# State-space block: first convolution tap from the bank, last gate slot after the first segment sums, last product inside a query slot

### What is the reference?

```python
xbc  = silu(causal_depthwise_conv(x @ W_xbc, conv_w, conv_b))   # 4 taps, 1536 features
xs, B, C = split(xbc)                                           # 16 heads of 64; 2 groups of 128 states
dt   = softplus(x @ W_dt + dt_bias);  a = -exp(a_log) * dt
# chunks of 128 tokens, so two of them
E    = exp(segsum(a))                                           # 128 x 128 for each head and chunk
Y    = (E * (C @ B.T)) @ (xs * dt)                              # within a chunk
Y   += exp(cumsum(a)) * (C @ state_of_the_chunk_before)         # from the state, second chunk only
Y   += d_skip * xs
y    = rms_norm(Y * silu(x @ W_z), ssm_norm_w)                  # z: the gate
```

### Which lines change?

Four moves. (1) The first tap and the bias of the convolution are made by ScalarE from the bank, ahead of its copy to CX, in place of VectorE from CX. (2) VectorE's softplus steps are cut in two parts, behind the slots 1 and 2. (3) TensorE sums the segments of units 0 and 1 ahead of the last z slot in place of behind it; ScalarE and VectorE take the decays of these units and the chunk scaling xce there too; the last z slot is first copied and gets its Silu in place after the last unit's exponential. ScalarE's w_hi of the second q slot, which goes with the last z slot, moves behind the second exponential. (4) The last unit's product is issued inside the first q slot, between its two halves of 24 matmuls (the argument between of gemm_a).

```diff
@@ -679,8 +679,26 @@
                 if b == 1:
                     z_slot(1)
             z_slot(2)
-            z_slot(3)
             pe.wait_ge(q("ssm.xt"), 4)
+
+            def segments(u):
+                pe.wait_ge(q("ssm.as"), u + 1)
+                if u >= 2:
+                    pe.wait_ge(q("ssm.e"), u - 1)
+                for k in range(4):
+                    last = mm(T[u % 2][:, k * P:(k + 1) * P], AS[u % 2][:, k, :], U[:], start=True, stop=True)
+                last.then_inc(q("ssm.seg"), 1)
+
+            def within_chunk(v):
+                c, g, hq = v // 4, v // 2 % 2, v % 2
+                pe.wait_ge(q("ssm.sc"), v + 1)
+                if v >= 4 and hq == 0:
+                    pe.wait_ge(q("ssm.yo"), v // 2 - 1)
+                for k in range(4):
+                    h = 8 * g + 4 * hq + k
+                    last = mm(O[g][:, (4 * hq + k) * HD:(4 * hq + k + 1) * HD], E[v % 2][:, k, :],
+                              xc[:, c, h * HD:(h + 1) * HD], start=True, stop=True)
+                last.then_inc(q("ssm.ydiag"), 1)
 
             def chunk_states():
 
@@ -698,33 +716,21 @@
                     mm(L[g][:, :], XB[:, 10 + g, P:2 * P], STt[:, g, :], start=True, stop=True).then_inc(q("ssm.off"), 1)
 
 
-            for u in range(9):
-                if u < 8:
-                    pe.wait_ge(q("ssm.as"), u + 1)
-                    if u >= 2:
-                        pe.wait_ge(q("ssm.e"), u - 1)
-                    for k in range(4):
-                        last = mm(T[u % 2][:, k * P:(k + 1) * P], AS[u % 2][:, k, :], U[:], start=True, stop=True)
-                    last.then_inc(q("ssm.seg"), 1)
-                if u >= 1:
-                    v = u - 1
-                    c, g, hq = v // 4, v // 2 % 2, v % 2
-                    pe.wait_ge(q("ssm.sc"), v + 1)
-                    if v >= 4 and hq == 0:
-                        pe.wait_ge(q("ssm.yo"), v // 2 - 1)
-                    for k in range(4):
-                        h = 8 * g + 4 * hq + k
-                        last = mm(O[g][:, (4 * hq + k) * HD:(4 * hq + k + 1) * HD], E[v % 2][:, k, :],
-                                  xc[:, c, h * HD:(h + 1) * HD], start=True, stop=True)
-                    last.then_inc(q("ssm.ydiag"), 1)
-                if u == 2:
+            segments(0)
+            segments(1)
+            z_slot(3)
+            for v in range(7):
+                within_chunk(v)
+                if v + 2 < 8:
+                    segments(v + 2)
+                if v == 1:
                     chunk_states()
-                if u == 4:
+                if v == 3:
                     from_states()
 
 
             for slot in range(4):
-                gemm_a(st["q"], slot, st["q"].j0 + slot, x_hi, x_lo)
+                gemm_a(st["q"], slot, st["q"].j0 + slot, x_hi, x_lo, between=(lambda: within_chunk(7)) if slot == 0 else None)
             transposes("ssmt", Y, lambda half: pe.wait_ge(q("ssmt.y"), nth("ssmt.y", 1)))
             for slot in range(4):
                 gemm_a(st["k"], slot, st["k"].j0 + slot, x_hi, x_lo)
@@ -1165,6 +1171,9 @@
                 splits_to(s.n0 + slot + AHEAD)
                 result(s, slot)
                 f0 = 2 * xbc_slot(slot)
+                for ft in (f0, f0 + 1):
+                    act_(XB[:, ft, :], G[(s.j0 + slot) % 2][:, (ft - f0) * S:(ft - f0 + 1) * S], ACT.Identity,
+                         bias=pc("conv_b", ft), scale=pc("conv_w", 36 + ft))
                 act_(CX[:, f0:f0 + 2, 3:3 + S], tiles2(G[(s.j0 + slot) % 2]), ACT.Copy)\
                     .then_inc(s_ev[(s.j0 + slot) % 2], 1)
                 if slot:
@@ -1188,20 +1197,27 @@
                 if b == 1:
                     z_silu(1)
             z_silu(2)
-            z_silu(3)
             act.wait_ge(q("ssm.cs"), 1)
             act_(dend[:], L[1][:, 0:H], ACT.Exp).then_inc(q("ssm.ex"), 1)
             act_(dout[:], L[1][:, H:2 * H], ACT.Exp).then_inc(q("ssm.ex"), 1)
             act_(cum[:], L[1][0:H, P:3 * P], ACT.Copy).then_inc(q("fox.sum"), 1)
+            last_z = Zs[:, :, 768:1024]
             for u in range(8):
                 act.wait_ge(q("ssm.seg"), u + 1)
                 if u >= 2:
                     act.wait_ge(q("ssm.ydiag"), u - 1)
                 act_(E[u % 2][:], T[u % 2][:, :].rearrange("p (k c) -> p k c", k=4), ACT.Exp).then_inc(q("ssm.e"), 1)
+                if u == 1:
+                    z = st["z"]
+                    splits_to(z.n0 + 3 + AHEAD)
+                    result(z, 3)
+                    act_(last_z, tiles2(G[(z.j0 + 3) % 2]), ACT.Copy).then_inc(s_ev[(z.j0 + 3) % 2], 1)
                 if u == 3:
                     for g in range(2):
                         act.wait_ge(q("ssm.state"), g + 1)
                         act_(STt[:, g, :], G[g][:, :], ACT.Copy).then_inc(q("ssm.st"), 1)
+            taken(act, st["z"].j0 + 3)
+            act_(last_z, last_z, ACT.Silu).then_inc(q("ssm.z"), 1)
             row_squares("ssmt", Y, xce[:])
 
 
@@ -1723,7 +1739,7 @@
                 .then_inc(s_ev[s.j0 % 2], 1)
             taken(dve, s.j0)
             v.tensor_scalar(tok["v"][:, :, 16:32], tok["v"][:, :, 16:32], -1.0, None, ALU.mult).then_inc(q("ssm.v"), 1)
-            def steps_and_gates():
+            def steps_begun():
                 dve.wait_ge(q("ssm.exp"), 2)
 
                 own(v.tensor_scalar(tok["den"][:], tok["e"][:], 2.0, None, ALU.add))
@@ -1731,7 +1747,12 @@
                 own(v.tensor_tensor(tok["y"][:], tok["y"][:], tok["e"][:], ALU.mult))
                 own(v.tensor_tensor(tok["y2"][:], tok["y"][:], tok["y"][:], ALU.mult))
                 own(v.tensor_scalar(tok["poly"][:], tok["y2"][:], 2.0 / 17, 2.0 / 15, ALU.mult, ALU.add))
-                for k in (13, 11, 9, 7, 5, 3, 1):
+                for k in (13, 11, 9):
+                    own(v.tensor_tensor(tok["poly"][:], tok["poly"][:], tok["y2"][:], ALU.mult))
+                    own(v.tensor_scalar(tok["poly"][:], tok["poly"][:], 2.0 / k, None, ALU.add))
+
+            def steps_and_gates():
+                for k in (7, 5, 3, 1):
                     own(v.tensor_tensor(tok["poly"][:], tok["poly"][:], tok["y2"][:], ALU.mult))
                     own(v.tensor_scalar(tok["poly"][:], tok["poly"][:], 2.0 / k, None, ALU.add))
                 own(v.tensor_tensor(tok["poly"][:], tok["poly"][:], tok["y"][:], ALU.mult))
@@ -1746,8 +1767,6 @@
                 splits_to(s.n0 + slot + AHEAD)
                 taken(dve, s.j0 + slot)
                 for ft in (2 * xbc_slot(slot), 2 * xbc_slot(slot) + 1):
-                    own(v.tensor_scalar(XB[:, ft, :], CX[:, ft, 3:3 + S], pc("conv_w", 36 + ft), pc("conv_b", ft),
-                                        ALU.mult, ALU.add))
                     for k in (2, 1, 0):
                         last = v.scalar_tensor_tensor(XB[:, ft, :], CX[:, ft, k:k + S], pc("conv_w", 12 * k + ft),
                                                       XB[:, ft, :], ALU.mult, ALU.add)
@@ -1755,6 +1774,8 @@
                             own(last)
                     last.then_inc(q("ssm.cv"), 1)
                 if slot == 1:
+                    steps_begun()
+                if slot == 2:
                     steps_and_gates()
 
 
@@ -1768,15 +1789,17 @@
                 dve.wait_ge(q("ssm.xt"), b + 1)
                 own(v.tensor_tensor(h8(xc[:, t, fh * 512:(fh + 1) * 512]), h8(XsT[:, t, fh * 512:(fh + 1) * 512]),
                                     heads8(dt_t[:, t, 8 * fh:8 * fh + 8]), ALU.mult))
-            dve.wait_ge(q("ssm.ex"), 2)
-            v.tensor_tensor(xce[:].rearrange("p (h d) -> p h d", h=H), xc[:, 0, :].rearrange("p (h d) -> p h d", h=H),
-                            bc(dend[:].unsqueeze(2), [P, H, HD]), ALU.mult).then_inc(q("ssm.xce"), 1)
             dve.wait_ge(q("ssm.cbm"), 1)
             for u in range(9):
                 if u < 8:
                     dve.wait_ge(q("ssm.e"), u + 1)
                     v.tensor_tensor(E[u % 2][:], E[u % 2][:], bc(CB[:, u // 2, :].unsqueeze(1), [P, 4, P]), ALU.mult)\
                         .then_inc(q("ssm.sc"), 1)
+                if u == 1:
+                    dve.wait_ge(q("ssm.ex"), 2)
+                    v.tensor_tensor(xce[:].rearrange("p (h d) -> p h d", h=H),
+                                    xc[:, 0, :].rearrange("p (h d) -> p h d", h=H),
+                                    bc(dend[:].unsqueeze(2), [P, H, HD]), ALU.mult).then_inc(q("ssm.xce"), 1)
                 if u and u % 2 == 0:
                     c, g = divmod(u // 2 - 1, 2)
                     cols = slice(g * 512, (g + 1) * 512)
@@ -1791,6 +1814,7 @@
                         dve.wait_ge(q("ssm.yo"), u // 2)
                         own(v.tensor_tensor(Y[:, c, cols], Y[:, c, cols], tmp, ALU.add))
             dve.wait_ge(q("ssm.yo"), 4)
+            dve.wait_ge(q("ssm.z"), 1)
             v.tensor_tensor(Y[:], Y[:], Zs[:], ALU.mult).then_inc(q("ssmt.in"), 1)
             row_scale("ssmt", Y)
```

### Where does the old version spend its time?

One profiled execution on the slowest core, in us unless ns is written; L12 is line 12 of the kernel. 1 busy time (PEld: TensorE's weight loads), 2 busy tenths in 40 slices (PEclk: granted clock), 3 DMA queues, 4 the chain that ended last, 5 costly groups with the idle time before them and its releaser, 6 DMA issues.

```text
span 1676.4 us, 31664 instructions
## 1 busy us (share of the span) xinstructions
PE 1606.0 (96%) x12992; PEld 1574.9 (94%) x12992; DVE 1066.1 (64%) x1572; ACT 826.6 (49%) x1180; POOL 169.6 (10%) x223
## 2 busy tenths in 40 slices
PE   4898999999999999999999999999998999999998
PEld 4898999999999999999999999999998889999998
DVE  7686777787546666565656556655555676566554
ACT  5344546765545444564544444444455545454442
POOL 2002120400012600020100000000100011010000
PEclk9999999999999999999999999999998999999999
DMA  9553691555543544562554465545644014245443
GB/s 372 205 185 118 228 354 72 201 209 185 191 176 126 208 177 162 182 232 96 180 177 177 164 211 178 184 159 186 211 154 166 37 51 156 101 178 191 170 167 118
DMA packets 44837, 293.14 MB, mean 175 GB/s; under 512 B 5168, under 2 KB 6464, under 8 KB 15168
## 3 DMA queue, kind: packets, MB, share of 16 engines
q1 hardware_dynamic: 40896, 265.49, 44.3%
q0 software_dynamic: 3840, 26.23, 4.1%
HBM read 288.02 MB, written 3.67 MB: 174 GB/s over the span
## 4 chain that ended last, share of the span: by engine, by line
PE 77%; DVE 13%; ACT 7%; DMA 2%; issue 1%; DVEq 0%; POOL 0%; SPq 0%; ACTq 0%
PE G L437 23%; PE G L439 23%; PE G L438 23%; DVE w_lo L1493 5%; ACT w_hi L995 3%; PE O L627 3%; DVE XB L1752 1%; DVE mod_w L1460 1%; PE L L957 1%; PE T L613 1%; PE L L849 1%; DVE X L1619 1%; ACT x_hi L1072 1%; DMA raw<-w_wouta 1%; DMA raw<-w_f1in 1%
## 5 line engine op out<-in xcount | busy, mean ns | idle before, releaser
L1493 DVE TENSOR_TENSOR w_lo<-raw,w_hi 128x2048 fp32r<-128x2048 f32 (+1 forms) x257 | 541.0, 2108 | 228.8 <-ACT w_hi L995 228.6
L437 PE MATMUL G<-x_hi,w_hi 128*128 128x256 f32 x2176 | 623.1, 286 | 11.2 <-DVE w_lo L1493 9.3
L438 PE MATMUL G<-x_lo,w_hi 128*128 128x256 f32 x2176 | 619.0, 284 | 0.0
L439 PE MATMUL G<-x_hi,w_lo 128*128 128x256 f32 x2176 | 618.8, 284 | 0.0
L995 ACT ACTIVATE w_hi<-raw 128x2048 fp32r<-128x2048 f32 (+1 forms) x261 | 459.7, 1764 | 143.2 <-DMA raw<-w_ffout 38.4
L437 PEld LDWEIGHTS G<-x_hi,w_hi 128*128 128x128 f32 x2176 | 420.0, 193 | 15.3 <-DVE w_lo L1493 11.4
L438 PEld LDWEIGHTS G<-x_lo,w_hi 128*128 128x128 f32 x2176 | 420.0, 193 | 0.1
L439 PEld LDWEIGHTS G<-x_hi,w_lo 128*128 128x128 f32 x2176 | 419.9, 193 | 0.0
L437 PE MATMUL G<-hid_hi,w_hi 128*128 128x256 f32 x1280 | 363.0, 284 | 1.7 <-DVE hid_lo L1525 1.6
L439 PE MATMUL G<-hid_hi,w_lo 128*128 128x256 f32 x1280 | 359.0, 281 | 0.0
L438 PE MATMUL G<-hid_lo,w_hi 128*128 128x256 f32 x1280 | 359.0, 280 | 0.0
(11 more groups left out here) (393 smaller groups left out, 1815.4 us busy)
## 6 DMA issues: line engine op xcount, KB each, us to landing
raw<-w_f1in SPq DMA_DIRECT2D x44, 1024.0 KB, 4.8
raw<-w_f2in SPq DMA_DIRECT2D x44, 1024.0 KB, 4.8
raw<-w_f1out SPq DMA_DIRECT2D x32, 704.0 KB, 4.0
raw<-w_f2out SPq DMA_DIRECT2D x32, 704.0 KB, 4.0
raw<-w_ffin SPq DMA_DIRECT2D x16, 1024.0 KB, 4.9
raw<-w_ffout SPq DMA_DIRECT2D x16, 1024.0 KB, 4.8
mod_x<-w_ada POOLq DMA_DIRECT2D x12, 1024.0 KB, 8.5
raw<-w_xk SPq DMA_DIRECT2D x8, 1024.0 KB, 6.3
```

Source lines behind the costliest of these rows:

```text
L437: mm(out, l_hi, r_hi, start=start, stop=False)
L438: mm(out, l_hi, r_lo, start=False, stop=False)
L439: return mm(out, l_lo, r_hi, start=False, stop=stop)
L1493: v.tensor_tensor(w_lo[b][:, 0:s.size], raw[b][:, 0:s.size], w_hi[b][:, 0:s.size].bitcast(F32), ALU.subtract).then_inc(s_lo, 1)
```

### How long did it take before?

| what | value |
|---|---|
| time, median of 3 (lowest, highest) | 1676.74 us (1672.93, 1677.93) |
| the profiled execution: its time, its span | 1678.11 us, 1676.4 us |
| busy: TensorE, VectorE, ScalarE, GpSimd | 96%, 64%, 49%, 10% |
| chain that ended last: TensorE, VectorE, ScalarE, DMA | 77%, 13%, 7%, 2% |
| lines of the chain: L437 to L439 (slots), L1493 (w_lo), L1752 (taps) | 23% each, 5%, 1% |
| TensorE busy from 86 to 133 us, 133 to 157 us, 157 to 176 us, 176 to 190 us | 43.10, 20.58, 17.70, 13.02 us |
| VectorE busy in the same four stretches | 40.72, 16.27, 9.16, 8.94 us |

### Did it help?

The edit hardly moved the run time (-0.21%).

The changed kernel takes 1674.69 us, median of 12 (1672.05 to 1678.52), beside 1678.74 us for the kernel before, median of 12: a ratio of 0.9979, 95% interval 0.9969 to 0.9989, or 3.5 us less by the ratio. In a second set of 12 it was again 0.9979 (0.9967 to 0.9992). The ratios leave out single slow executions at a low granted clock (1749.83 us at 0.84 of the changed kernel and 2219.59 us at 0.65 of the kernel before, both in the second set).

The account below looks back on a forecast made before the run. VectorE was taken to bound the convolution, with TensorE waiting on other engines. Tiles 3.4 us earlier, first product 4.9, last product's end 3.4; with the clock loss moved, 3.4 to 3.7 us remain: 1673.0 us, range 1669.0 to 1676.5.

Parts of the forecast that it names:

- VectorE's unbroken run: Convolution: VectorE runs without a gap from 91.9 to 133 us; last tiles and second gate slot expected 3.4 us earlier.
- The saving: Convolution: twelve first-tap passes of 0.34 to 0.36 us leave VectorE, about 4.3 us of its unbroken run.
- The delay: Convolution: two ScalarE passes of about 0.4 us stand ahead of the first slot's copy and give 0.7 us back.
- TensorE waits 3.9 us in the convolution for weight splits: Convolution: TensorE, fed by VectorE, waits 3.9 us in all for its weight splits, and for the last convolved tiles.
- 2.96 us wait ahead of the first product: Units: about 1.4 us of this wait for decay products stays; the first product starts 4.9 us earlier than 157.07.
- the last product comes late: First query slot: last product 2.9 us of matmuls later, less a 1.2 us wait; its end about 3.4 us earlier.
- The serial tail of 12.5 us: Last product's end to third query slot: gating, squares, root, scale, split untouched, 12.5 us; TensorE idles some 4 us, not 1.
- The slow clock: Units: about 1.6 us lost at granted clock 0.91 should vanish and come back behind the third query slot's longer wait.

### Why was the prediction right, and where its steps were off?

The kernel was forecast 3.7 us faster, 1673.0 us, with 1669.0 to 1676.5 us as the range; it measured 1674.69 us, 3.5 us faster than the kernel before beside it, which itself measured 1678.74 us and not the 1676.74 us that the forecast started from. The main cause is the convolution: with the first tap and the softplus steps changed alone, and all orders as before, the kernel took 1675.07 us beside 1680.18 us (ratio 0.9974, interval 0.9959 to 0.9988), as much as the whole change; with the new orders alone it took 1679.72 us (0.9998, 0.9986 to 1.0011). That the gain is the first tap's and not the softplus steps' is read from the traces and has no run of its own: the steps fill VectorE for 6.0 us in one piece as in two. The forecast had this shape too: 3.4 us from the convolution, more in the units, and the more given back in the tail.

- **VectorE's unbroken run bounds the convolution, and twelve passes less end it earlier.** The mechanism is right, both of its terms were too small, and the errors cancel in part. The last convolved tiles were forecast 3.4 us earlier; counted from a transfer issued at the end of the first xbc slot, the transposes that wait for them came 3.7 us earlier (131.13 less 92.97, beside 133.52 less 91.64). The saving was taken as 4.3 us and was 5.2: VectorE's run from the first tap to the end of the last went from 41.1 us without a wait to 36.5 us with a wait of 0.59. In a slot without GpSimd beside it the taps fill 2.87 us in place of 3.77 (from their start to that of the next work), which is 0.45 us for each pass that went, where 0.36 had been counted. The delay was taken as 0.7 us and was 1.5: two ScalarE passes ahead of the first copy took 0.92 us from the first's start to the copy's (92.55 to 93.47), which brought VectorE's first tap 0.90 us later, and at the second slot VectorE waited another 0.59 us for the copy, which the forecast had at nothing:

```profile
99.85 2.96 DVE L1771 SCALAR_TENSOR_TENSOR XB<-CX,par,XB 128x256 f32<-128x256 f32 x6 [0.59 <-ACT CX L1177]
```

The Trainium skill ("ScalarE: Activation LUTs", section "What ACT_TABLE_LOAD costs") gives 186 ns plus 0.833 ns for each element of a row, 93 ns for each operand read by pointer, and an overlap of 93 ns back to back; by that, an estimate, two passes of 256 with two pointers each come to 0.98 us. The trace's 0.92 us is near it.
- **TensorE waits 3.9 us in the convolution for weight splits.** Misread: 0.98 of the 3.9 us is the wait at the third query slot, behind the units; 2.87 us lie in the convolution. The sum did not use it.
- **About 1.4 us of the 2.96 us wait ahead of the first product would stay, because ScalarE rounds the second query slot only behind the second decay.** Right: 1.44 us, and the chain runs through that split: VectorE was idle 3.82 us until the rounded slot came, and split it from 149.48 to 151.7. The first product came 5.3 us earlier after the first xbc slot, where 4.9 were forecast, the difference being the convolution's.
- **Inside the query slot the last product comes late, and its end is only 3.4 us earlier.** The mechanism held: its decay was ready at 171.4 us and it started at 172.97. The size did not: counted as above its end came 4.25 us earlier in one profile, where the clock fell in the units, and 5.9 us in the other, where it did not. (The terms named for it, 4.9 less 2.9 plus 1.2, give 3.2.) With the product put straight behind the one before it, the v loads came 3.3 to 4.9 us sooner than in two profiles of the changed kernel. In the whole time the two kernels cannot be told apart (0.9968 and 0.9979, with overlapping intervals).
- **The serial tail of 12.5 us stays, and TensorE idles some 4 us at the third query slot.** Right: 12.5 us from the end of the last product to the slot's start, and 3.84 us of idle time, in both profiles.
- **The slow clock vanishes in the units and comes back, at 1.6 us, behind that longer wait.** Mis-sized on both sides. Behind the 3.84 us wait the half clock reached 5.7 us into the work, 2.9 us lost in place of 1.6. In the units the remaining wait of 1.44 us was followed by a fall in one profile of the changed kernel, and by none in the other. With the wait at the third query slot filled by 30 unused matmuls the clock stayed whole there and the v loads came 2.6 us sooner; in the kernel with the orders alone, 2.4 us.

So the sum is nearer than its parts, and that is in part luck. With a fall of the clock in the units, as before, the third query slot came 4.25 us earlier in place of 3.4; the units' slow stretch, forecast to go, went in one of two profiles; and the slow stretch at the third slot took 2.9 us in place of 1.6. Up to the v loads that left 1.8 and 3.4 us in two profiles, and 3.5 us in the time. The new orders bring the units forward and then hand this to a wait that nothing was moved into; alone they are worth 0.3 us, with an interval from 1.8 us lost to 2.4 us gained.

The Trainium skill ("TensorE: Matmul & The Clock Gate", Part 1) says that a busy engine is given the full clock and that an idle one loses it. The trace agrees at the third query slot, where TensorE idled 3.84 us and the granted clock was 0.66 from 183 to 193 us. The same part of the Trainium skill says that the moment of the rise to the full clock varies from run to run. Here it was the fall that varied: the same wait of 1.44 us, in the same program, was followed by one in one execution and not in another.

### What carries over to other kernels?

Where an engine runs without a gap and others wait for it, passes taken off it show in the time, less what the engine that takes them over delays it: 5.2 us of VectorE's work less 1.5 us of waiting for ScalarE brought the convolved tiles 3.7 us forward, and with the first tap and the softplus steps changed alone the v loads came 3.8 us earlier and the time fell by 4.4 us. A pass can be worth more than its own duration: 0.45 us here, where 0.36 was read from its row. Work moved forward to cover a wait is worth what arrives at the next join: look for the next place where the program's order makes TensorE wait for a serial tail, and count the slow clock behind that wait with it; here a wait of 3.84 us was followed by 2.9 us lost at half clock. When an effect is of the size of the scatter, compare intervals between two fixed events around the changed part rather than whole spans.

### What did the runs show of the hardware?

- Whether the clock falls is not settled by the length of one wait. Waits of 3.84 and 3.85 us at the third query slot were followed by half clock three times of three, the 2.96 us in the units twice of two, and the 1.44 us there once in six executions; with the last product put back, a second wait of 1.43 us some 15 us after the first was followed by one. Waits of 1.3 to 1.6 us around the xbc slots (three in each of the three kernels with the first tap on VectorE) were followed by none. The stretches of half clock lasted 3.4 us in the units and 6.8 us behind the third query slot's wait.
- A stretch that the change does not touch scatters by more than the change is worth. From the first load of nq to the first load of no, a thousand microseconds behind the changed part and in the same order in all kernels, 142.9 to 147.8 us passed in the eight profiles, 146.2 in the kernel before and 142.9 in the changed one, where the granted clock from 1176 to 1320 us is 0.94 and 0.96. So 3.3 of the 5.4 us between the profiled spans lie there. Both profiles of the changed kernel lie at the low end; whether the shift of some microseconds has a part in that stays open.
- VectorE's taps take longer beside GpSimd, and not every VectorE pass does. The six taps of one slot took 4.40 us while GpSimd made AS, 2.96 us otherwise; the weight split ahead of them (113.86 us), which also ran beside GpSimd, took its usual 2.29 us. VectorE's timeline in the changed kernel, and GpSimd's row:

```profile
116.07 4.40 DVE L1771 SCALAR_TENSOR_TENSOR XB<-CX,par,XB 128x256 f32<-128x256 f32 x6
...
122.59 2.96 DVE L1771 SCALAR_TENSOR_TENSOR XB<-CX,par,XB 128x256 f32<-128x256 f32 x6
```

```profile
114.03 4.20 POOL L2161 TENSOR_TENSOR AS<-SG,a_t 128x512 f32<-128x512 f32 x2 [60.85 <-DVE a_t L1762]
```

One such GpSimd pass takes 1.04 us in the units, and two took 4.20 us here, so both sides took longer.
